# Folding queries into key weights with one plain fp32 matmul in place of three products of split halves

### What does this kernel compute?

```python
h = rmsnorm(x, norm_g[layer])
proj = jnp.einsum('bsd,de->bse', h, w_in[layer])
# stick-breaking attention (8 heads x 128)
z = jnp.einsum('bthd,bshd->bhts', qi, k, preferred_element_type=jnp.float32) * scale
log_beta = jnp.where(mask, jax.nn.log_sigmoid(z), -jnp.inf)
log_1m_beta = jnp.where(mask, jax.nn.log_sigmoid(-z), 0.0)
tail = lax.cumsum(log_1m_beta, axis=3, reverse=True) - log_1m_beta
w = jnp.exp(log_beta + tail)
o = jnp.einsum('bhts,bshd->bthd', w.astype(v.dtype), v)
# beside it: sparse attention (8 heads, top 256 keys), gates, one output projection, residual, rmsnorm
```

### What was edited?

The pieces of the fold units are no longer split. TensorE reads the raw weights and the turned queries (q_t, one fp32 copy in place of q_hi and q_lo) as plain fp32, one matmul for each output tile instead of three. It waits for the load of the unit itself, and a raw buffer that held a fold unit is released when TensorE is done with the unit instead of when it is split. All else, the copies of the folds, the direct pieces and their splits among it, stays as it was.

```diff
+def is_whole(item):
+    kind, n = item
+    return kind == "p" and WU[WP[n][0]][0] == "fold"
...
-            q_hi = alloc(early, "q_hi", [P, SB_HEADS, P], F32R)
-            q_lo = alloc(early, "q_lo", [P, SB_HEADS, P], F32R)
+            q_t = alloc(early, "q_t", [P, SB_HEADS, P])
...
                     last = RAW_ITEMS[before]
-                    if SPLIT_BY[last]:
+                    if last[0] == "w" and WU[last[1]][0] == "fold":
+                        sp.wait_ge(piece_done, OF_UNIT[last[1]] + 1)
+                    elif SPLIT_BY[last]:
                         sp.wait_ge(lo_made, SPLIT_BY[last])
...
             def split_hi(kind, n):
+                if is_whole((kind, n)):
+                    return
...
             def split_lo(kind, n):
-                if by_pool((kind, n)):
+                if by_pool((kind, n)) or is_whole((kind, n)):
                     return
...
-                wait_piece(p)
-                r = p % SPLIT
+                keys, came_in, count = raw_of(("w", WP[p][0]))
+                if h0 == 0:
+                    pe.wait_ge(came_in, count)
                 for h in range(h0, h0 + PIECE // (FOLD_CHUNKS * P)):
                     head = FOLD_HEADS * part + h
                     for c in range(FOLD_CHUNKS):
                         at = (FOLD_CHUNKS * h + c) * P
-                        cols = slice(at % PIECE, at % PIECE + P)
                         out = fold_banks[f % 2][:, c, h * P:(h + 1) * P]
-                        nc.tensor.matmul(out, w_hi[r][:, cols], q_hi[:, head, :], start=True, stop=False)
-                        nc.tensor.matmul(out, w_hi[r][:, cols], q_lo[:, head, :], start=False, stop=False)
-                        mm = nc.tensor.matmul(out, w_lo[r][:, cols], q_hi[:, head, :], start=False, stop=True)
+                        mm = nc.tensor.matmul(out, keys[:, at:at + P], q_t[:, head, :], start=True, stop=True)
                 mm.then_inc(piece_done, 1)
```

More of the change, by code:

```diff
@@ L214 @@
 ITEMS = split_items()
-AT = {item: i for i, item in enumerate(ITEMS)}
+def is_whole(item):
+    kind, n = item
+    return kind == "p" and WU[WP[n][0]][0] == "fold"
+AT = {item: i for i, item in enumerate(item for item in ITEMS if not is_whole(item))}
 def by_pool(item):
@@ L221, in by_pool @@
     return kind == "p" and WU[WP[n][0]][0] in POOL_SPLITS and n % SPLIT == SPLIT - 1
-LO_AT = {item: i for i, item in enumerate(item for item in ITEMS if not by_pool(item))}
-POOL_LO_AT = {item: i for i, item in enumerate(item for item in ITEMS if by_pool(item))}
+LO_AT = {item: i for i, item in enumerate(item for item in AT if not by_pool(item))}
+POOL_LO_AT = {item: i for i, item in enumerate(item for item in AT if by_pool(item))}
 PIECES_OF = {("w", u): [("p", p) for p, w in enumerate(WP) if w[0] == u] for u in range(len(WU))}
@@ L370, in project @@
         piece_done = sem("piece_done")
-        q_sb_turned, q_sb_hi, q_sb_lo = sem("q_sb_turned"), sem("q_sb_hi"), sem("q_sb_lo")
+        q_sb_turned, q_sb_out = sem("q_sb_turned"), sem("q_sb_out")
         row_summed = sem("row_summed")
@@ L663, in indexer @@
                     act.wait_ge(q_sb_turned, 1)
-                    nc.scalar.activation(q_hi[:].rearrange("p h s -> p (h s)"), rel1[:].rearrange("p s n -> p (s n)"),
-                                         ACT.Copy).then_inc(q_sb_hi, 1)
+                    nc.scalar.activation(q_t[:].rearrange("p h s -> p (h s)"), rel1[:].rearrange("p s n -> p (s n)"),
+                                         ACT.Copy).then_inc(q_sb_out, 1)
                 elif kind == "trig" and n == TRIG_SINES:
@@ L834, in copy_fold @@
                 nc.vector.tensor_copy(dst, src).then_inc(fold_dve, 1)
[L836 to L839, removed]
             def turn_tables(step):
@@ L931, in indexer @@
             def indexer(kind, n):
-                if kind == "queries_sb":
-                    split_queries()
-                elif kind == "trig":
+                if kind == "trig":
                     turn_tables(n)
@@ L1102, in fold @@
                 if h0 == 0 and f == 0:
-                    pe.wait_ge(q_sb_lo, 1)
+                    pe.wait_ge(q_sb_out, 1)
                     pe.wait_ge(own_copied, OWN_GROUPS)
```

### What does the profiler show before the change?

The page is one execution under the profiler, slowest core; times in us unless marked ns, Lnnn a source line. Parts: engine busy times, 40 slices in busy tenths (PEclk is TensorE's granted clock), DMA queues, the critical chain, the costliest instruction groups (busy, mean ns, idle before and its releaser), DMA issues. The chain is left out here.

```text
span 724.0 us, 9230 instructions; the slowest of 8 cores (697.9 to 724.0 us)
## 1 busy us (share of the span) xinstructions
PE 666.4 (92%) x3465; PEld 573.9 (79%) x3465; DVE 504.9 (70%) x683; ACT 351.0 (48%) x520; POOL 98.8 (14%) x91
## 2 busy tenths in 40 slices
PE   3999999999999999899899999299999899699994
PEld 3888788878888889798788898289989898588862
DVE  3875666686676746646666789389889954779866
ACT  5774655575666624433444650153343232656453
POOL 1000100000000010110100010032253536100000
PEclk9977888888899979899999999699999999599998
DMA  6866688968899973453611220768343310744583
GB/s 208 261 185 201 205 263 275 286 212 254 291 291 285 273 244 134 158 170 99 222 56 65 92 85 12 232 258 293 126 175 117 117 66 0 274 163 146 153 274 124
DMA packets 41883, 132.87 MB, mean 184 GB/s; under 512 B 4736, under 2 KB 11024, under 8 KB 41200
## 3 DMA queue, kind: packets, MB, share of 16 engines
q1 hardware_dynamic: 37664, 117.87, 50.6%
q0 software_dynamic: 4176, 14.43, 5.8%
HBM read 118.13 MB, written 14.16 MB: 183 GB/s over the span
## 5 line engine op out<-in xcount | busy, mean ns | idle before, releaser
L750 DVE TENSOR_TENSOR w_lo<-raw,w_hi 128x512 fp32r<-128x512 f32 x178 | 120.0, 691 | 65.9 <-ACT w_hi L597 61.8
L597 ACT ACTIVATE w_hi<-raw 128x512 fp32r<-128x512 f32 x178 | 109.1, 629 | 101.5 <-PE acc L994 47.0
L992 PE MATMUL acc<-y_hi,w_hi 128*128 128x512 f32 (+3 forms) x288 | 110.4, 383 | 11.0 <-DVE w_lo L750 11.0
L993 PE MATMUL acc<-y_lo,w_hi 128*128 128x512 f32 (+3 forms) x288 | 109.8, 381 | 0.0
L994 PE MATMUL acc<-y_hi,w_lo 128*128 128x512 f32 (+3 forms) x288 | 109.7, 381 | 0.0
L992 PEld LDWEIGHTS acc<-y_hi,w_hi 128*128 128x128 f32 x288 | 57.9, 201 | 20.8 <-DVE w_lo L750 11.0
L1000 PE MATMUL acc_own<-w_hi,own_hi 128*128 128x512 f32 x160 | 68.6, 429 | 0.9 <-DVE w_lo L750 0.6
L1472 PE MATMUL s_u<-s_w_hi,s_x_hi 128*128 128x512 f32 (+1 forms) x192 | 66.6, 347 | 0.9 <-DVE s_x_lo L1413 0.9
L1001 PE MATMUL acc_own<-w_lo,own_hi 128*128 128x512 f32 x160 | 67.2, 420 | 0.0
L1002 PE MATMUL acc_own<-w_hi,own_lo 128*128 128x512 f32 x160 | 67.2, 420 | 0.0
L1474 PE MATMUL s_u<-s_w_hi,s_x_lo 128*128 128x512 f32 (+1 forms) x192 | 66.5, 347 | 0.0
(11 more groups left out here) (266 smaller groups left out, 1419.3 us busy)
## 6 DMA issues: line engine op xcount, KB each, us to landing
raw<-in_w_own SPq DMA_DIRECT2D x54, 512.0 KB, 6.4
a_wo_raw<-in_w_out SPq DMA_DIRECT2D x32, 512.0 KB, 4.5
raw<-in_w_fold SPq DMA_DIRECT2D x16, 512.0 KB, 5.1
s_x_raw<-in_x_nat SPq DMA_DIRECT2D x16, 512.0 KB, 3.7
s_v_raw<-in_w_sbv SPq DMA_DIRECT2D x16, 512.0 KB, 5.0
left<-in_w_own SPq DMA_DIRECT2D x13, 512.0 KB, 6.6
share<-in_w_own SPq DMA_DIRECT2D x13, 512.0 KB, 5.9
folded<-fold_out POOLq DMA_DIRECT2D x8, 768.0 KB, 4.8
```

The costliest lines, as they stand in the source:

```text
L597: nc.scalar.activation(w_hi[r][:, 0:width], src[:, cols], ACT.Copy).then_inc(hi_made, 1)
L750: nc.vector.tensor_tensor(w_lo[r][:, 0:width], src[:, cols], w_hi[r][:, 0:width].bitcast(F32), ALU.subtract).then_inc(lo_made, 1)
L992: nc.tensor.matmul(out, w_hi[r][:, cols], y_hi[:, k, toks], start=k == 0, stop=False)
L993: nc.tensor.matmul(out, w_hi[r][:, cols], y_lo[:, k, toks], start=False, stop=False)
```

### How fast was the old version?

| what | value |
|---|---|
| time, median of 3 runs | 710.66 us (709.28 to 781.09) |
| profiled execution, span of the slowest core | 724.0 us |
| span of the eight cores in it | 697.9 to 724.0 us |
| PE (TensorE matmul) busy | 666.4 us, 92% |
| DVE (VectorE) busy | 504.9 us, 70% |
| ACT (ScalarE) busy | 351.0 us, 48% |
| fold stage (first fold matmul to last) | 249.7 to 334.9 us |
| granted TensorE clock, 240 to 250, 250 to 260, 260 to 270 us | 1.00, 0.90, 0.59 |
| the same, 290 to 300, 300 to 310, 310 to 320 us | 0.95, 0.71, 1.00 |
| PE waits for VectorE's low half at a direct piece | one, 3.6 us |
| PE waits for ScalarE's copy at a fold unit | one, 0.8 us |

### What happened to the run time?

Change in run time: -1.3%.

The changed kernel stands to the kernel before as 0.9874, 95% interval 0.9836 to 0.9911: 1.3% faster, about 9 us of 710. That ratio is taken from the executions in which every core was granted nearly the same TensorE clock (698.7 and 702.24 us for the changed kernel, 0.96 to 0.97 of full speed), while in its other two (714.57 and 766.86 us) some cores were granted 0.80 to 0.93. The median of all four is 708.4 us, beside 717.98 us for the kernel before in the same measurement (first 710.66). On a second chip, where the kernel before took 722.73 us, the changed kernel took 711.83 us: 0.9853, interval 0.9822 to 0.9885.

The account below looks back on a forecast made before the run. TensorE was taken to bound the kernel between 249 and 335 us; 13.9 us saved in fold units, less 1.7, 2.0 and 0.6 us of waits, left 9.6 us, giving 701 us, range 695.5 to 707.5.

Parts of the forecast that it names:

- The price of a plain fp32 matmul: Fold units on TensorE: eight plain fp32 matmuls, priced from the attention's value product, take 1.79 us, 0.87 us less per unit.
- The splits free nothing on the path: ScalarE and VectorE: the vanished splits ran ahead of TensorE, so dropping them frees nothing on the path.
- A wait of the third unit, 1.7 us lost: Third fold unit can't start before 255.96, held by a copy waiting on a store; first two units' gain becomes waiting.
- A quarter of a microsecond of wait in each round: Direct pieces: low halves ready 2.04 us after a second unit lasting 1.79; about 0.25 us wait in eight rounds, 2.0 us.
- 0.25 + 0.6: Round with the sines: usual 0.25 us wait plus 0.6 us more, as the second unit's whole gain is lost.
- The sum: Whole kernel: 13.9 - 1.7 - 2.0 - 0.6 = 9.6 us gained, giving 701.0 us.
- The range: Whole kernel's time: 695.5 to 707.5 us around a predicted 701 us; within 2% given 0.88.
- The feared fall of the clock after every new wait: Rounds' new small waits lower the granted clock in six more rounds: 24 us added, about 725 us; slower given 0.04.

### Why the direction and the size came out, and why the stated range missed

**Main cause.** The kernel is about 9 us faster (ratio 0.9874, interval 0.9836 to 0.9911; 0.9853 on a second chip) because TensorE, which bounds the fold stage, needs 1.78 us for a fold unit of eight tiles instead of 2.63 to 2.68. Three fp32r matmuls of 128 columns start 0.111 us apart, 0.333 us for a tile; a plain fp32 matmul runs as two records 0.112 us apart, 0.224 us. Over 16 units that is 13.9 us. Two runs show it. With four of the eight plain matmuls of each unit run twice, so that a unit was 2.68 us again, and everything else as changed, the kernel took 726.48 us beside 711.83 us for the changed kernel and 722.73 us for the kernel before on that chip, so nothing of the gain was left (ratio 1.0045, interval 1.0024 to 1.0066). With TensorE's part alone, every split still made and waited for, the kernel took 720.73 us where the kernel before took 729.66 us on that chip, 1.2% less.

**What became of the 13.9 us.** Some 2.8 us went to waits that shorter units expose: 0.40 us in round 1 (rounds are counted from 0), 0.31 us in each of five others, 0.9 us in round 4. In the first measurement the direct piece of round 2 came another 0.9 to 5.7 us later (median 2.6), since it waited for a store. The fold stage got 7.9 us shorter there (medians of 90.8 and 82.9 us), and 80.2 us long on a second chip where half of the cores were spared that last wait.

**The price of a plain fp32 matmul** was forecast from the attention's value product of the same shape, eight in 1.79 us, and measured as 1.78 us. This step held. It is a price for 128 columns only. Behind one another, fp32r matmuls of 128 columns start 0.111 us apart where each brings 128x128 weights, but 0.060 us apart with weights of 128x16 (changed kernel, core 7, granted clock 1.00):

```profile
64.45 0.22 PE L1153 MATMUL acc_own<-own_hi,w_hi 128*16 128x128 f32 x1
64.51 0.23 PE L1154 MATMUL acc_own<-own_lo,w_hi 128*16 128x128 f32 x1
```

So in the old fold units something other than the 128 columns set the pace, and three products paid for it three times. That it is the loading of the weights is likely but was not tested. At 512 columns the order turns round. Kernel before, core 7, granted clock 1.00:

```profile
72.75 1.90 PE L1069 MATMUL rel<-squares,ones 128*128 128x512 f32 x4
74.08 0.80 PE L1000 MATMUL acc_own<-w_hi,own_hi 128*128 128x512 f32 x1
74.72 0.39 PE L1001 MATMUL acc_own<-w_lo,own_hi 128*128 128x512 f32 x1
...
245.33 0.39 PE L1135 MATMUL acc<-y_hi,w_hi 128*128 128x512 f32 x1
245.56 0.39 PE L1136 MATMUL acc<-y_lo,w_hi 128*128 128x512 f32 x1
```

An fp32r matmul of 512 columns takes 0.23 us from start to start (median 0.227). From 72.75 to 74.72 us TensorE ran two plain fp32 matmuls (four records) and one of those, which leaves 0.87 us for each plain one, beside 0.68 us for three fp32r products. The Trainium skill's page "FP8 and Floating Point Precision", section "TensorE Precision Notes", gives true fp32 four passes through the array. The trace agrees, if one pass is put at the pace of a 512-column fp32r matmul: four of them would be 0.91 us beside 0.87 measured, and for a quarter of the columns 0.227 us beside 0.224 (both products are estimates).

**The splits free nothing on the path** held too: with the splits gone but the units as long as before, no gain was left, and with the splits kept and the units short, the kernel was 1.2% faster, although it lost some 1.5 us to small waits inside the fold stage.

**A wait of the third unit, 1.7 us lost: wrong.** The forecast took over a wait of 0.76 us for a copy that was held by an earlier store. It had been read on the slowest core of the profile before, which ran the fold stage at a low granted clock in parts. No other core of that profile had it, and after the change none had. On core 0 of the changed kernel the third unit began right behind the second, 1.79 us after its start:

```profile
231.88 1.95 PE L1120 MATMUL acc_own<-q_t,raw 128*128 128x128 f32 x16
233.66 1.95 PE L1120 MATMUL rel<-q_t,raw 128*128 128x128 f32 x16
235.45 1.95 PE L1120 MATMUL acc_own<-q_t,raw 128*128 128x128 f32 x16
```

**A quarter of a microsecond of wait in each round: held** in kind. TensorE's direct piece needs low halves that are ready at a fixed time after the second unit's start; it now starts 2.10 us after it, 0.31 us late instead of 0.25 (0.40 in round 1). It was set down for eight rounds and came in seven, since round 0 has no direct piece. In round 4, in which VectorE and ScalarE also make tables of sines, the wait grew from 3.61 to 4.50 us on every core, 0.9 us in all for that round, where 0.25 + 0.6 had been set down.

**The first fold store: not foreseen.** The forecast has no term for it. The folds are copied into two buffers, so the copy of round 2 must wait until GpSimd's store of round 0 has landed, and the split for TensorE's direct piece stands behind that copy. TensorE now reaches round 2 sooner, and the store lands later, since the weight loads beside it start sooner: the next two were issued 0.5 and 2.3 us after the store, and in the kernel before 5.3 and 9.5 us after it (core 7). The store took 10.6 to 15.4 us instead of 8.6 to 11.7, and the direct piece of round 2 waited 1.03 to 5.83 us. On the slowest core the wait was followed by a granted clock of 0.71 (1.00 in the round after), in which the direct piece took 7.2 us instead of 5.3:

```profile
253.50:260.70 7.20, 7.20 (x24) 5.97 (x25) 4.48 (x9) 0.00 (x0) 0.83 (x1) 0.71 0.38 135
264.60:269.90 5.30, 5.30 (x25) 4.56 (x26) 3.90 (x7) 0.50 (x1) 0.83 (x1) 1.00 0.86 295
```

(columns: stretch, length, busy time of PE, PEld, DVE, ACT and POOL, granted clock, DMA share, GB/s.) With the loads of round 3 and later held until that store had landed, and the store at its old place in GpSimd's queue, it took 5.9 to 10.4 us and the wait was gone on seven of eight cores. So the crowd of weight loads delays it. Moving the store to ScalarE's own queue was no remedy: it went in packets of 1.0 KB there, took up to 20.3 us, and the wait grew to 10.3 us. What the wait costs the kernel's time on that second chip is nothing that shows: without it the kernel took 711.88 us, with it 711.83, and the slowest core of the changed kernel there had none. Its cost in the first measurement, where the slowest core had the longest (fold stage 86.6 us, beside 80.4 on the core with the shortest), wasn't isolated.

**The sum** was therefore near partly by luck: 9.6 us of gain were forecast (ratio 0.9864) and 9 measured (0.9874), with a loss of 1.7 us that didn't come and one of 1 to 6 us per core that had no term.

**The range missed.** It ran from 695.5 to 707.5 us, and the median of the four executions is 708.4. The step that failed is the base of the sum: the gain was taken from 710.66 us as the time of the kernel before, although one of the three executions behind that median had taken 781.09. With a fourth execution the kernel before has a median of 717.98, 7.3 us more, and on two other chips 722.73 and 729.66 us. Taken from 717.98, the forecast gain would have given 708.4 us. The two executions of the changed kernel in which every core had a granted clock of 0.96 to 0.97, 698.7 and 702.24 us, lie in the range; the two in which some cores had 0.80 to 0.93, 714.57 and 766.86 us, lie beyond it. The gain was sized well enough; the scatter of the granted clock between executions and chips is wider than the range allowed.

**The feared fall of the clock after every new wait** didn't come after the small ones: the direct piece that followed a wait of 0.31 us ran at a granted clock of 1.00 (the second of the two rows above). It did come after the longer ones. In the changed kernel's first profile the direct piece of round 2 took 6.6 to 7.2 us, at a granted clock of 0.71 to 0.78, on the four cores that had waited 3.0 us or more, and 5.3 us at 1.00 on the four that had waited 1.0 to 2.5 us. Such a wait thus cost 1.3 to 1.9 us on top of itself. The length of the wait alone doesn't decide it: on the second chip one core waited 1.81 us and then took 6.9 us, and another waited 2.63 us and took 5.3.

### What carries over to other kernels?

At 128 moving columns three fp32r products of split halves cost more on TensorE (0.333 us) than one plain fp32 matmul (0.224 us), and at 512 columns less (0.68 against 0.87 us); price both from rows of the same shape before splitting operands, and count the records of a matmul. When a stage gets faster, list the transfers that must land before a double buffer is reused and ask which loads the same change lets start earlier: here they crowded the one store that mattered. Look also for work that is ready but stands behind a blocked copy in an engine's program. Read a wait on several cores before putting it in a sum, and take the base of a range from the spread of all runs, not from one median.

### What did the runs show of the hardware?

- A plain fp32 matmul of 128x128 by 128 columns shows as two records and holds TensorE for 0.224 us at a granted clock of 1.00, twice an fp32r matmul of that shape (0.111 us). At 512 columns it takes 0.87 us, nearly four times the 0.227 us of fp32r. With weights of 128x16 an fp32r matmul of 128 columns takes 0.060 us.
- The same 768 KB store went in 1.0 KB packets from ScalarE's queue, while GpSimd's queue, which carries it otherwise, moved 3.7 KB a packet. Beside weight loads it took up to 20.3 us from the first and up to 15.4 us from the second, while the quickest of the eight stores took 4.2 us.
- On one chip four cores ran their first fold units at a granted clock of 0.81, and a unit of eight plain fp32 matmuls took 2.14 us instead of 1.79. On core 0 the stretch had begun 8 us before, under fp32r matmuls, and was the latest of several of about 14 us, so the plain fp32 matmuls didn't bring it. On two other chips all units of plain fp32 kept the full pace in the profiles. What brings it wasn't settled.
